# Head sums between projection chunks, a map scaled on GpSimd, chunk ends by pairs, conditioning blocks moved

**Profiler page.** How to read it: one execution, slowest core, us unless ns; L and a number is a source line. 1 busy time by engine, 2 the same in 40 slices (tenths; PEclk the granted TensorE clock), 3 DMA queues, 4 the chain that set the end, 5 groups by cost and what they waited for, 6 DMA issues and landing times. The chain is left out here.

```text
span 4217.9 us, 62645 instructions
## 1 busy us (share of the span) xinstructions
PE 3827.2 (91%) x23712; PEld 3274.3 (78%) x23712; DVE 2652.3 (63%) x5252; ACT 1614.2 (38%) x3540; POOL 629.5 (15%) x665
## 2 busy tenths in 40 slices
PE   6999998999999999998999889888889998998887
PEld 4788765788788867897878888777778788887776
DVE  6878556677755556555346666776563476677774
ACT  3222536322332345442225444444322254444443
POOL 1100000000000000000000144444300001444442
PEclk9999998999999999998999999999999999999999
DMA  5554211354433311542033699999820346999998
GB/s 213 201 189 169 77 40 51 106 193 165 136 138 131 129 72 33 199 180 100 21 130 137 240 419 419 420 419 419 371 80 27 124 150 251 419 419 419 419 419 336
DMA packets 135053, 905.05 MB, mean 215 GB/s; under 512 B 14855, under 2 KB 15879, under 8 KB 35168
## 3 DMA queue, kind: packets, MB, share of 16 engines
q0 software_dynamic: 95552, 620.97, 36.5%
q1 hardware_dynamic: 39200, 280.08, 18.5%
HBM read 899.90 MB, written 5.28 MB: 215 GB/s over the span
## 5 line engine op out<-in xcount | busy, mean ns | idle before, releaser
L2533 PE MATMUL ps<-arena 128*128 128x128 f32 x6560 | 845.7, 285 | 155.9 <-ACT arena L2597 154.8
L2533 PEld LDWEIGHTS ps<-arena 128*128 128x128 f32 x6560 | 795.0, 197 | 217.9 <-ACT arena L2597 212.4
L2688 DVE CUSTOM_DVE_ANT_0 arena<-arena 128x1024 f32<-128x1024 f32 x410 | 502.5, 1226 | 325.9 <-DMA arena<-peer_uv,arena 325.2
L630 DVE TENSOR_TENSOR w_lo<-wt,w_hi 128x1024 fp32r<-128x1024 f32 x388 | 475.2, 1225 | 327.4 <-ACT w_hi L612 302.1
L2660 POOL DMA_INDIRECT arena<-peer_uv,arena x410 | 441.4, 1077 | 1579.1 <-DVEq L2651 988.1
L665 PE MATMUL ps<-h_hi,w_hi 128*128 128x512 f32 (+1 forms) x1744 | 643.5, 371 | 30.9 <-DVEq L631 19.2
L612 ACT ACTIVATE w_hi<-wt 128x1024 fp32r<-128x1024 f32 x388 | 407.6, 1058 | 626.7 <-PE ps L665 598.1
L665 PE MATMUL ps<-h_hi,w_lo 128*128 128x512 f32 (+1 forms) x1744 | 635.4, 366 | 0.0
L665 PE MATMUL ps<-h_lo,w_hi 128*128 128x512 f32 (+1 forms) x1744 | 594.1, 368 | 11.7 <-DVE h_lo L759 10.8
L454 PE MATMUL ps<-hT,wt 128*128 128x256 f32 x1632 | 404.4, 385 | 4.8 <-DVE hT L543 3.8
L665 PEld LDWEIGHTS ps<-h_hi,w_hi 128*128 128x128 f32 x1744 | 332.4, 191 | 93.5 <-issue 23.3
(11 more groups left out here) (347 smaller groups left out, 5510.7 us busy)
## 6 DMA issues: line engine op xcount, KB each, us to landing
wt<-wstream SPq DMA_DIRECT2D x262, 1024.0 KB, 4.8
ada_t<-adastream POOLq DMA_DIRECT2D x133, 512.0 KB, 3.6
arena<-peer_uv,arena POOLq DMA_INDIRECT x410, 20.2
arena<-adastream POOLq DMA_DIRECT2D x11, 512.0 KB, 26.6
bias_by_query<-bias_by_distance POOLq DMA_DIRECT2D x1, 4096.0 KB, 16.7
arena<-bias_by_query POOLq DMA_DIRECT2D x1, 3072.0 KB, 11.8
xT<-tokens SPq DMA_DIRECT2D x1, 2048.0 KB, 15.2
cst<-consts SPq DMA_DIRECT2D x1, 1816.0 KB, 9.1
```

The source lines that it names most:

```text
L630: self.step(self.dve.tensor_tensor(lo, raw_group(g), hi.bitcast(F32), ALU.subtract))
L2533: ins = pe.matmul(y_banks(t)[m // 4][:, (m % 4) * P:(m % 4 + 1) * P], row[:, D + m * P:D + (m + 1) * P], diag[n % DIAGS], start=s == 0 and ...
L2688: dve.tensor_tensor_reduce(u, u, ztok[:, t], 1.0, 0.0, ALU.mult, ALU.add, hbuf[:, t, s:s + 1]).then_inc(dot_ready.sem, 1)
```

**Timings so far.**

| what | value |
|---|---|
| time, median of 3 runs | 4231.69 us (4227.73 to 4236.51) |
| the profiled execution | 4219.72 us, span 4217.9 us |
| TensorE busy | 3827.2 us (91%) |
| VectorE busy | 2652.3 us (63%) |
| ScalarE busy | 1614.2 us (38%) |
| GpSimd busy | 629.5 us (15%) |
| mean granted TensorE clock | 0.974 |

**Reference program.**

```python
def ffn_step(t, sh, sc, g, wi, wo):
    return t + 0.5 * g * swiglu(modulate(rms(t), sh, sc), wi, wo)      # swiglu: (silu(h@wi_g) * (h@wi_u)) @ wo

# conditioning: 72 blocks of 128 values for each of 2 layers
mod_l = jax.nn.silu(c) @ ada_w[i] + ada_b[i];  mod_c = jax.nn.silu(c_ctx) @ ada_w[i] + ada_b[i]

def attend(q, k, v):                       # 8 heads, two maps each, 512 or 256 keys
    s = jnp.einsum('bqhcd,bkhcd->bhcqk', q, k) * scale
    p = jax.nn.softmax(s, axis=-1)
    a = p[:, :, 0] - lam * p[:, :, 1]
    return jnp.einsum('bhqk,bkhe->bqhe', a, v)

def finish(o):
    o = rms_gain(o, subln_gain) * (1.0 - lam_init)     # mean square over the 128 values of a head
    return o.reshape(..., A_WIDTH) @ w_o
```

**Modification.** Four edits. The last chunk of every ramp goes by pairs of columns: both products with the high half of the input and the one with its low half for two columns, then for the next two. In the output projection the sum of head k+2 is issued ahead of chunk k. In the attention, GpSimd scales the second map, and VectorE combines the maps of a unit one unit later. In the feed-forwards, the conditioning blocks of the first 8 places go to later places. One line was added where the queue of GpSimd enters stage 2.

```diff
+        def pe_by_chunk(pe, SW, columns, T, key, before=lambda k: None):
+
+            def high(k, c, bank):
+                hi, lo = SW.next(*key(k, c))
+                SW.mm(bank[:, 0:T], ((hi, h_hi[:, k, 0:T]), (lo, h_hi[:, k, 0:T])), k == 0, False, None)
+                return hi
+
+            for k in range(DC - 1):
+                before(k)
                 pe.wait_ge(h_hi_ready.sem, h_hi_ready.due(pe))
...
+            k = DC - 1
+            before(k)
+            pe.wait_ge(h_hi_ready.sem, h_hi_ready.due(pe))
+            for i in range(0, len(columns), 2):
+                ws = [high(k, c, bank) for c, _, bank in columns[i:i + 2]]
+                if i == 0:
+                    pe.wait_ge(h_ready.sem, h_ready.due(pe))
+                for hi, (_, r, bank) in zip(ws, columns[i:i + 2]):
+                    SW.mm(bank[:, 0:T], ((hi, h_lo[:, k, 0:T]),), False, True, r.full)
...
         def dve_ffn(dve, step, which, l, sub, T, following, ada=(), nxt=None, first=False):
-            ada = spread(ada, 2 * HALF_GROUPS - 4) + 4 * [[]]
+            ada = 2 * ABREAST * [[]] + spread(ada, 2 * HALF_GROUPS - 2 * ABREAST - 4) + 4 * [[]]
...
                 raw()
                 weights.ahead()
                 hidden(j)
-                dve_ada(dve, step, ada[2 * j] + ada[2 * j + 1])
...
                     dve.wait_ge(SA.raised, u + 1)
-                    inverse = step.mark(dve.reciprocal(rs, rs))
+                    dve.reciprocal(rs, rs).then_inc(a_inverse, 1)
...
-                if 1 <= i < n + 1:
-                    step.reached(inverse)
-                    scaled = step.mark(dve.tensor_scalar(p[:, 1, 0:w], p[:, 1, 0:w], rs[:, 1:2], small[:, 0:1],
-                                                         ALU.mult, ALU.mult))
-                    step.reached(scaled)
+                if 2 <= i < n + 2:
+                    u = i - 2
+                    k0, k1 = keys_of(A_UNITS[u][1])
+                    w = k1 - k0
+                    p, a, rs = a_probs[u % 3], a_mixed[u % 3], rsum[:, u % 8, :]
+                    dve.wait_ge(a_scaled, u + 1)
                     dve.scalar_tensor_tensor(out=a[:, 0:w], in0=p[:, 0, 0:w], scalar=rs[:, 0:1], in1=p[:, 1, 0:w],
                                              op0=ALU.mult, op1=ALU.add).then_inc(SA.even, 1)
...
+        def pool_a_attend(pool):
+            for u, (h, q) in enumerate(A_UNITS):
+                k0, k1 = keys_of(q)
+                p, rs = a_probs[u % 3][:, 1, 0:k1 - k0], rsum[:, u % 8, :]
+                pool.wait_ge(a_inverse, u + 1)
+                pool.tensor_scalar(p, p, rs[:, 1:2], small[:, 0:1], ALU.mult, ALU.mult).then_inc(a_scaled, 1)
...
         def pe_a_out(pe, W, mm):
             SW = SplitWeights(pe, W)
-            for h in range(A_HEADS):
-                pe.wait_ge(A_.free, A_.given_back())
-                pe.wait_ge(sqo_ring.full, sqo_ring.filled())
-                mm(A_.claim(), ones, sqo_ring.take()).then_inc(A_.full, 1)
-            pe_split_project(pe, SW, "a_w_o", range(0, D, P), TOK, D_, 4)
+            def head_sum(h):
+                if h < A_HEADS:
+                    pe.wait_ge(A_.free, A_.given_back())
+                    pe.wait_ge(sqo_ring.full, sqo_ring.filled())
+                    mm(A_.claim(), ones, sqo_ring.take()).then_inc(A_.full, 1)
+
+            head_sum(0)
+            head_sum(1)
+            pe_split_project(pe, SW, "a_w_o", range(0, D, P), TOK, D_, 4, lambda k: head_sum(k + 2))
```

More of the change, by code:

```diff
@@ L685, in h_parts @@
             return h_hi[:, k, t0:t1], h_lo[:, k, t0:t1]
-        def pe_by_chunk(pe, SW, columns, T, key):
-            for k in range(DC):
-                pe.wait_ge(h_hi_ready.sem, h_hi_ready.due(pe))
[L691 to L695, removed]
-                pe.wait_ge(h_ready.sem, h_ready.due(pe))
-                for hi, (c, r, bank) in zip(ws, columns):
-                    SW.mm(bank[:, 0:T], ((hi, h_lo[:, k, 0:T]),), False, k == DC - 1, r.full if k == DC - 1 else None)
@@ L700, in pe_split_project @@
-        def pe_split_project(pe, SW, name, cols, T, r, abreast=0):
+        def pe_by_chunk(pe, SW, columns, T, key, before=lambda k: None):
[5 more added lines that the diff above has]
+                before(k)
+                pe.wait_ge(h_hi_ready.sem, h_hi_ready.due(pe))
+                ws = [high(k, c, bank) for c, _, bank in columns]
+                pe.wait_ge(h_ready.sem, h_ready.due(pe))
+                for hi, (_, _, bank) in zip(ws, columns):
+                    SW.mm(bank[:, 0:T], ((hi, h_lo[:, k, 0:T]),), False, False, None)
+            k = DC - 1
[7 more added lines that the diff above has]
+                    SW.mm(bank[:, 0:T], ((hi, h_lo[:, k, 0:T]),), False, True, r.full)
@@ L702, in pe_split_project @@
+        def pe_split_project(pe, SW, name, cols, T, r, abreast=0, before=lambda k: None):
             if abreast:
                 pe.wait_ge(r.free, r.given_back(abreast))
-                pe_by_chunk(pe, SW, [(c, r, r.claim()) for c in cols[:abreast]], T, lambda k, c: (name, 0, k * P, c))
+                pe_by_chunk(pe, SW, [(c, r, r.claim()) for c in cols[:abreast]], T, lambda k, c: (name, 0, k * P, c),
+                            before)
             for c in cols[abreast:]:
@@ L1173, in dve_a_attend @@
                     u = i - 1
-                    k0, k1 = keys_of(A_UNITS[u][1])
-                    w = k1 - k0
-                    p, a, rs = a_probs[u % 3], a_mixed[u % 3], rsum[:, u % 8, :]
+                    rs = rsum[:, u % 8, :]
                     dve.wait_ge(SA.raised, u + 1)
-                    inverse = step.mark(dve.reciprocal(rs, rs))
+                    dve.reciprocal(rs, rs).then_inc(a_inverse, 1)
                 if i >= LAG + 2:
@@ L1183, in dve_a_attend @@
                     dve.tensor_copy(oT[:, h, q * P:(q + 1) * P], value_banks[x % 2][:, 0:P]).then_inc(SA.stored, 1)
-                if 1 <= i < n + 1:
-                    step.reached(inverse)
-                    scaled = step.mark(dve.tensor_scalar(p[:, 1, 0:w], p[:, 1, 0:w], rs[:, 1:2], small[:, 0:1],
-                                                         ALU.mult, ALU.mult))
-                    step.reached(scaled)
+                if 2 <= i < n + 2:
[4 more added lines that the diff above has]
+                    dve.wait_ge(a_scaled, u + 1)
                     dve.scalar_tensor_tensor(out=a[:, 0:w], in0=p[:, 0, 0:w], scalar=rs[:, 0:1], in1=p[:, 1, 0:w],
                                              op0=ALU.mult, op1=ALU.add).then_inc(SA.even, 1)
+        a_inverse, a_scaled = sem("a_inverse"), sem("a_scaled")
+        def pool_a_attend(pool):
[4 more added lines that the diff above has]
+                pool.tensor_scalar(p, p, rs[:, 1:2], small[:, 0:1], ALU.mult, ALU.mult).then_inc(a_scaled, 1)
         def pe_a_out(pe, W, mm):
             SW = SplitWeights(pe, W)
-            for h in range(A_HEADS):
-                pe.wait_ge(A_.free, A_.given_back())
-                pe.wait_ge(sqo_ring.full, sqo_ring.filled())
-                mm(A_.claim(), ones, sqo_ring.take()).then_inc(A_.full, 1)
-            pe_split_project(pe, SW, "a_w_o", range(0, D, P), TOK, D_, 4)
+            def head_sum(h):
[6 more added lines that the diff above has]
+            pe_split_project(pe, SW, "a_w_o", range(0, D, P), TOK, D_, 4, lambda k: head_sum(k + 2))
             SW.close()
@@ L2849, in _ @@
             for n in range(N_STAGES):
+                if n == 2:
+                    pool_a_attend(pool)
                 if n == 6:
```

**Effect.** Run time went down by 1.2%.

| what | before | after |
|---|---|---|
| time, median | 4233.94 us (4 runs, 4227.73 to 4236.51) | 4180.69 us (4 runs, 4179.68 to 4195.34) |
| ratio, 95% interval | | 0.9884, 0.986 to 0.9909 |
| the profiled execution | 4219.72 us, span 4217.9 us | 4179.91 us, span 4178.1 us |
| mean granted TensorE clock | 0.974 | 0.979 |

The kernel became 53 us faster by the medians, twice the forecast 26 us. (The ratio of 0.9884 stands for 49 us. One of the four executions after took 4195.34 us, at a mean granted clock of 0.974 in place of 0.978 or 0.979.) The two profiled executions differ by only 39.8 us: the one of before was 14 us quicker than its median.

What follows compares the result with a forecast made beforehand. TensorE works almost without a gap in the first block, so only stretches where it starves count. Ramps 14, output projection 7 and attention 5 sum to 26 us off 4231.69, giving 4206 us, range 4192 to 4221.

Steps and rivals of the forecast that it cites:

- The direction: Whole kernel: the change makes it faster, chance 0.91, against 0.06 for the same and 0.03 for slower.
- these three stretches: First block: the change acts on three stretches where TensorE starves: feed-forward ramps, output projection and first attention.
- Ramps, 14 us: Feed-forward ramps: of 16.8 us TensorE waits for low halves of split weights, 14 us go.
- VectorE has room for the blocks later: Feed-forwards behind the ramp: VectorE can carry the conditioning blocks in fewer places, being busy 42.77 us of 50.
- Output projection, 7 us: Output projection: chunks fill the 11.5 us head sums wait for ScalarE's squares; part of 22 us merely moves; 7 us gained.
- Attention, 5 us: First attention: VectorE sheds scalings, 8.6 us for the 16 of full width alone; a third comes through, 5 us.
- The rival, that GpSimd sets the pace of the attention: Attention: GpSimd's scaling at 4 us per unit adds 57 us, time ends near 4268 us; chance of slower 0.03.

**Why the kernel gained twice what was forecast.**

The forecast was 26 us (ramps 14, output projection 7, attention 5), to 4206 us; the kernel went from 4233.94 to 4180.69 us, 53 us less. The cause has two parts. The first block gained 37.5 us by the traces, because the edits took away TensorE's waits and the work at low clock beside them: the waits for low halves fell from 19.2 to 0.9 us, and the start of the output projection from 46.5 to 33.7 us. The rest, 15.8 us by subtraction, lies outside the touched code and goes, in the kernels traced, with TensorE's clock there. Some 10 us of it come and go without a change to that code: with the whole change and 45 idle products, 37.5 us long, ahead of the second block the kernel took 4228.09 us, not 4218. Whether the later moment or the idle products themselves did it was not tried apart.

**The direction, and that these three stretches were the ones: right.** No other stretch of the first block moved by more than 2 us.

**Ramps, 14 us: mis-sized, about 21 us** (37.5 less 13.5 and 2.8), nearly all of it in the first two feed-forwards, 10.1 and 9.1 us. The sum took 14 of 16.8 us of waits for low halves, counted up to 1350 us; up to 1750 us they were 19.2, and 18.3 of them went. It missed two things more. A stretch of waits also holds work at low clock: after the wait of 3.00 us in the first ramp of the kernel before, eight products start 0.43 us apart where 0.23 is usual, 1.6 us more. And ending by pairs was taken for the removal of one short wait per ramp. Alone it gained 14.3 us in the first block, near the 15.1 us of the moved blocks: it starts VectorE's chain in the first ramp some 3 us sooner. The two overlap (their sum with the other two edits is 43.1 us, the whole change gave 37.5); alone, the blocks left 7.8 us of the waits for low halves and the pairs 11.8. Some 1.2 us of the 21 are chance: between two traces of the changed code the first silu started at 91.90 or 93.05 us, as the clock of 84 to 98 us was 1.00 or 0.88 (0.88 in the kernel before).

**VectorE has room for the blocks later: right in the stretches, not at the end.** Between the first residual add and the end of the first feed-forward some 4 us are given back: TensorE waits 3.5 us for the summed parts where it waited 0.8, and its next products run at half clock (2.04 us in place of 1.10).

**Output projection, 7 us: mis-sized, 13.5 us.** The forecast had it that the sum and the chunk of a head together exceed ScalarE's pace, so that a good part of 22 us of chunks is merely moved. They do exceed it, but by little. By the trace of the change its products start 0.23 us apart, the full pace, within the first chunk, and sum and chunk then took 3.6 us per head, hardly more than ScalarE's own 3.4, so nearly all chunks fit under the norm of the heads. With the sums alone between the chunks the stretch gained 12.8 us.

**Attention, 5 us: too much, 2.8 us.** Once settled, a unit of 512 keys took 2.54 us in place of 2.63, with TensorE busy 25.00 of 25 us (604 to 629 us), and a unit of 256 keys 1.48 in place of 1.70. By the starts of the maxima the units of 512 keys gained 2.0 us. Those of 256 keys gained 1.2 us and not the 3 us that their settled pace would give, as the first four took 1.9 to 2.3 us each, with TensorE still busy 10.87 of 11 us; and the longer chain at the end cost 0.4. The scaling alone moved to GpSimd took 2.5 us off the first block and nothing off the time (4232.29 against 4231.95). The rival, that GpSimd sets the pace of the attention and the time ends near 4268 us, didn't come: 1.25 us of scaling fit into a unit of 2.54. The Trainium skill, GPSIMD Engine Reference, section Engine selection, has one-input elementwise work on GpSimd at roughly line rate; here the scaling of one input by two scalars took 1249 ns against VectorE's 538, 2.3 times as long, and the measurement decides.

**The term that was not in the sum: the clock of the second block.** The forecast let everything behind the first block shift without change. But in the recurrence, where TensorE does small products with short waits between them, the same 865 products took 123.8 us (clock 0.94), 129.7 (0.88) or 137.4 (0.83) in three traces. Changed kernels land in one or the other: with the blocks alone moved the kernel gained 27.0 us, of them 15.1 in the touched part; with the pairs alone 8.1 of 14.3. The Trainium skill, TensorE: Matmul & The Clock Gate, Part 1, says that the gate follows how busy the array has been lately, on a count of its own that doesn't restart with a kernel, so that the point of a change varies. The traces agree as far as they go: ten runs of one kernel (only the sums moved) fell into two groups some 15 us apart, with mean granted clocks of 0.977 to 0.979 and 0.970 to 0.974; and in two traces whose kernels are the same up to there, eight products at 88 us took 2.12 or 3.54 us. What selects the group is open: kernels whose second blocks began within 1 us of each other (14.3 and 15.1 us early) took opposite courses in the one trace of each, and by their times in the other runs too, and the delay moved eight runs of ten, not ten. That the median runs of the kernel before lose their time in these stretches is argued from the profiled ones; no such run was traced, only one that was 14 us quicker.

**What to carry to other kernels.**

When an engine starves in a ramp, price the whole stretch (products done per us, and its clock) against a stretch at full pace, not the listed waits; and look for what starts the late engine's chain, which may be worth as much as taking work off it. Where one engine paces a short chain, put the other engine's next work into its waits. And before trusting a median difference of some 10 us, split it with the traces at an instruction behind the touched code: here untouched code moved by up to 17 us, enough to hide a gain of 2.5 us, and a gain of 15.1 us showed as 27.0. Look ahead of the edit too: 1.6 of those 15.1 us were there before the first moved instruction.

**What the runs showed of the hardware.**

For 20 us TensorE was nearly always busy and yet at the lower clock level of 1.2 GHz. In the recurrence of the kernel before, in the stretches view:

```profile
1980.00:2000.00 20.00, 19.27 (x79) 17.48 (x80) 4.46 (x7) 2.98 (x5) 0.00 (x0) 0.50 0.00 1
```

19.27 of 20 us are busy at a granted clock of 0.50; in the 20 us before them TensorE was busy 12.02 us, at 0.74. The matching 20 us of the changed kernel did 125 products at 0.91, in place of 79:

```profile
1942.50:1962.50 20.00, 17.59 (x125) 15.93 (x125) 9.25 (x14) 5.37 (x9) 0.00 (x0) 0.91 0.01 2
```

At the higher clock the engine was done sooner and waited more, 2.4 us of 20, and yet had the higher clock for most of them.
